# A transformer trunk on 8 cores: feed-forward weight slots loaded by twos, the first slot in three parts

## What was changed

The 126 feed-forward slots up to the last two are loaded two at a time, by 63 DMAs of 2 MiB in rows of 16 KiB, into two neighbouring buffers, when both are free. For this the weights lie in pairs in HBM, and the buffer of the gate weights becomes the fourteenth of the ring's tensor. The last two slots stay single. The DMA `opening` comes in three parts of one, one and two chunks, each followed by its own scaling on VectorE, now ahead of the multiplication of `wz`. TensorE does seven products on constants ahead, not five. The memsets of the idle cores go over a ring that is one buffer longer, 25 times and not 27.

```diff
-AWAKE = 27
+AWAKE = 25
...
+DOUBLE_FROM, DOUBLE_TO = FIRST["w_up"], len(SLOTS) - 2
+NEIGHBOURS = [(b, b + 1) for b in range(0, RING, 2)] + [LRU_LENT, H_LENT, (TMP_LENT, CTX_LENT), GLA_FREED]
+
+def is_double(s):
+    return DOUBLE_FROM <= s < DOUBLE_TO
+
 def place_slots():
     free = [(after, b if b < FIRST_BUFFER else -1, end) for b, after, end in SPANS]
-    fills, places = [0] * BUFFERS, []
+    fills, places, buffer_of = [0] * BUFFERS, [], []
     for s in range(len(SLOTS)):
         free = [f for f in free if s < f[2]]
+        if is_double(s):
+
+            if (s - DOUBLE_FROM) % 2 == 0:
+                ready = {b: after for after, b, end in free if end == len(SLOTS)}
+                after, two = min((max(ready[b] for b in two), two) for two in NEIGHBOURS)
+                free = [f for f in free if f[1] not in two] + [(s + 2, b, len(SLOTS)) for b in two]
+                fills[two[0]] += 1
+                places += 2 * [(two[0], fills[two[0]], after)]
+                buffer_of += two
+            continue
         after, b, end = min(free)
         free.remove((after, b, end))
         b %= BUFFERS
         fills[b] += 1
         places.append((b, fills[b], after))
+        buffer_of.append(b)
         free.append((s + 1, b, end))
-    return places
-
-PLACES = place_slots()
+    return places, buffer_of
+
+PLACES, BUFFER_OF = place_slots()
...
-        ring = sb("ring", [P, RING, KPS, NB])
+        ring = sb("ring", [P, RING + 1, KPS, NB])
-        gate_w = sb("gate_w", [P, 4, C_BLKS, P])
+        gate_w = ring[:, RING].rearrange("p c n -> p (c n)").rearrange("p (a g j) -> p a g j", a=4, g=C_BLKS)
...
-        opening = lru_area[:, 0:KC + HALF * (SEQ + NB)], lru_area[:, KC + HALF * (SEQ + NB):KC + 2 * HALF * (SEQ + NB)]
-        (x_a, w_a), (x_b, w_b) = ((area.take(HALF, SEQ), area.take(HALF, NB)) for _ in range(2))
+        x_and_w = area.take(KPS, SEQ + NB)
+        cuts = [0, KC + SEQ + NB, KC + 2 * (SEQ + NB), KC + KPS * (SEQ + NB)]
...
+        def two_slots(b):
+            flat = {LRU_LENT[0]: lru_area, H_LENT[0]: h_all.rearrange("p k n -> p (k n)"), TMP_LENT: gla_area,
+                    GLA_FREED[0]: gla_area[:, 2 * KPS * NB:]}.get(b)
+            if flat is None:
+                flat = ring.rearrange("p b c n -> p (b c n)")[:, b * KPS * NB:]
+            return flat[:, 0:2 * KPS * NB]
...
+                if is_double(s) and (s - DOUBLE_FROM) % 2:
+                    return
...
-                sp.dma_start(slot(s).rearrange("p c n -> p (c n)"), t[name][i]).then_inc(landed[b], 16)
-
-
-            for half in range(2):
-                sp.dma_start(opening[half], t["opening"][:, half * opening[0].shape[1]:][:, 0:opening[half].shape[1]]).then_inc(opened[half], 16)
+                if is_double(s):
+                    sp.dma_start(two_slots(b), t["doubles"][(s - DOUBLE_FROM) // 2]).then_inc(landed[b], 16)
+                else:
+                    sp.dma_start(slot(s).rearrange("p c n -> p (c n)"), t["singles"][s - DOUBLE_TO] if s >= DOUBLE_TO else t[name][i]).then_inc(landed[b], 16)
+
+
+            for i in range(3):
+                sp.dma_start(lru_area[:, cuts[i]:cuts[i + 1]], t["opening"][:, cuts[i]:cuts[i + 1]]).then_inc(opened[i], 16)
...
-            for i in range(5):
+            for i in range(7):
                 pe.matmul(ps[:, 0, 0:P], ones[:, :], ones[:, :], start=True, stop=True)
 
             def conv_input(i):
-                pe.wait_ge(xg_ready, i + 2 if i else 1)
+                if i > 0:
+                    pe.wait_ge(xg_ready, i + 3)
                 for kc in range(4 * i, 4 * i + 4):
-                    if kc == 2:
-                        pe.wait_ge(xg_ready, 2)
+                    if kc < 3:
+                        pe.wait_ge(xg_ready, kc + 1)
...
-                    for half, v in enumerate((x_a, x_b)):
-                        act.wait_ge(opened[half], 16)
-                        ins = nc.scalar.activation(x_sq[:, HALF * half:HALF * (half + 1), :], v, ACT.Square)
+                    act.wait_ge(opened[0], 16)
+                    for half in range(2):
+                        act.wait_ge(opened[half + 1], 16)
+                        ins = nc.scalar.activation(x_sq[:, HALF * half:HALF * (half + 1), :], x_and_w[:, HALF * half:HALF * (half + 1), 0:SEQ], ACT.Square)
...
-            scale_x(0)
+            scale_x(0).then_inc(xg_ready, 1)
+            dve.wait_ge(opened[1], 16)
             scale_x(1).then_inc(xg_ready, 1)
+            dve.wait_ge(opened[2], 16)
+            scale_x(2)
+            scale_x(3).then_inc(xg_ready, 1)
             dve.wait_ge(early_landed, 16)
...
+    ff = np.stack([shared[name][i] for name, i in SLOTS[DOUBLE_FROM:]])
+    del shared["w_up"], shared["w_down"]
+    n = DOUBLE_TO - DOUBLE_FROM
+    shared["doubles"], shared["singles"] = ff[:n].reshape(n // 2, 2, P, -1).transpose(0, 2, 1, 3).reshape(n // 2, P, -1), ff[n:]
```

More of the change, by code:

```diff
@@ L265, in build_program @@
         lru_slots = lru_area[:, 0:3 * KPS * NB].rearrange("p (b c n) -> p b c n", b=3, c=KPS)
-        buffers = [ring[:, b] for b in range(RING)] + [gate_w.rearrange("p a g j -> p (a g j)").rearrange("p (c n) -> p c n", c=KPS)]
+        buffers = [ring[:, b] for b in range(RING)] + [ring[:, RING]]
         buffers += [lru_slots[:, b] for b in (2, 0, 1)] + [halves[:, b] for b in range(2)]
@@ L271, in slot @@
         def slot(s):
-            return buffers[PLACES[s][0]]
+            return buffers[BUFFER_OF[s]]
+        def two_slots(b):
[4 more added lines that the diff above has]
+            return flat[:, 0:2 * KPS * NB]
         def x_chunk(kc):
-            return x_rest[:, kc - KPS, :] if kc >= KPS else (x_a, x_b)[kc // HALF][:, kc % HALF, :]
+            return x_rest[:, kc - KPS, :] if kc >= KPS else x_and_w[:, kc, 0:SEQ]
         ps = ctx.enter_context(nc.psum_tensor("ps", [P, 8, NB], F32))
@@ L309, in build_program @@
         slots_used, early_landed, late_landed, gatew_landed = (sem(n) for n in ("slots_used", "early_landed", "late_landed", "gatew_landed"))
-        opened, masks_landed, masks_used = [sem(f"opened{i}") for i in range(2)], sem("masks_landed"), sem("masks_used")
+        opened, masks_landed, masks_used = [sem(f"opened{i}") for i in range(3)], sem("masks_landed"), sem("masks_used")
         x_landed = [None] + [sem(f"x_landed{i}") for i in range(1, 4)]
@@ L448, in _ @@
                 load_slot(s)
-            sp.dma_start(gate_w[:, :, :, :].rearrange("p a g j -> p (a g j)"), t["gate_w"]).then_inc(gatew_landed, 16)
+            sp.dma_start(ring[:, RING].rearrange("p c n -> p (c n)"), t["gate_w"]).then_inc(gatew_landed, 16)
             for s in range(8, len(SLOTS)):
@@ L497, in weights @@
                 if s0 == 0 and kc < KPS:
-                    return (w_a, w_b)[kc // HALF][:, kc % HALF, :]
+                    return x_and_w[:, kc, SEQ:]
                 return slot(s0 + kc // KPS)[:, kc % KPS, :]
@@ L1148, in _ @@
             for i in range(4):
[L1149 to L1152, removed]
+                if i > 0:
+                    dve.wait_ge(x_landed[i], 16)
+                    for kc in range(4 * i, 4 * i + 4):
+                        ins = scale_x(kc)
+                    ins.then_inc(xg_ready, 1)
                 dve.wait_ge(x_squared, i + 1)
@@ L1463 @@
         x = x.T.reshape(4, KC // 4, P, SEQ).transpose(0, 2, 1, 3).reshape(4, P, -1)
-        halves = [v[:, i * n:(i + 1) * n] for i in range(2) for v, n in ((x[0], HALF * SEQ), (shared["w_in"][0], HALF * NB))]
-        opening = np.concatenate([columns_of(a["norm_mix_pre"], KC), *halves], axis=1)
+        chunks = [v[:, i * n:(i + 1) * n] for i in range(KPS) for v, n in ((x[0], SEQ), (shared["w_in"][0], NB))]
+        opening = np.concatenate([columns_of(a["norm_mix_pre"], KC), *chunks], axis=1)
         x = np.ascontiguousarray(x[1:])
```

## The computation

```python
def reference(...):
    h = rmsnorm(x, norm_mix_pre)
    aq, ak, av, bq, bk, bv, bg, zf, zb, cx, cy = split(h @ w_in)
    oc = rglru_mixer(cx, cy, ...)      # conv over tokens, then recurrences
    mixed = concat([windowed_gqa(...), gla_mixer(...), oc]) @ w_out
    x = x + rmsnorm(mixed, norm_mix_post)
    x = x + rmsnorm(cross_attention(rmsnorm(x, norm_x_pre), rmsnorm(mem, norm_mem), xq, xk, xv, xo), norm_x_post)
    h = rmsnorm(x, norm_ff_pre)
    ff = square(relu(h @ w_up)) @ w_down      # 2048 -> 8192 -> 2048
    x = x + rmsnorm(ff, norm_ff_post)
```

## Where the time went without the edit

| | |
|---|---|
| time, median of 3 | 668.57 us (667.46 to 668.74) |
| profiled execution: time, span | 669.35 us, 667.2 us (core 4) |
| spans of cores 0, 2, 4, 6 | 664.3, 666.3, 667.2, 666.3 us |
| PE, PEld, DVE, ACT busy | 605.1, 270.2, 109.7, 90.6 us |
| moved by DMA | 262.36 MB, mean 393 GB/s |
| slices of 16.7 us with least DMA after the first | 75 GB/s (100 to 117 us), 302 and 256 GB/s (150 to 183 us) |
| slices from 183 us to the last but one | 389 to 423 GB/s |
| chain that ended last | PE 67%, DMA 29%, ACT 2% |

### One profiled run, no edit

One profiled execution on the slowest core, in us unless ns is written; L12 is line 12 of the kernel. 1 busy time (PEld: TensorE's weight loads), 2 busy tenths in 40 slices (PEclk: granted clock), 3 DMA queues, 4 the chain that ended last, 5 costly groups with the idle time before them and its releaser, 6 DMA issues.

```text
span 667.2 us, 6480 instructions; the slowest of 8 cores (605.6 to 667.2 us)
## 1 busy us (share of the span) xinstructions
PE 605.1 (91%) x2818; PEld 270.2 (40%) x2818; DVE 109.7 (16%) x194; ACT 90.6 (14%) x153; POOL 6.0 (1%) x16
## 2 busy tenths in 40 slices
PE   7999999999998999999999899998777787787875
PEld 5768344578543334575533333332122121222221
DVE  4373736300402001120200200000000000000001
ACT  2024636111205112100001100000000000000000
POOL 0000000000000000000000000000000000000000
PEclk9999999998999999999999799999999999999999
DMA  8999992997699999999999999999999999999994
GB/s 316 422 421 365 394 425 75 413 417 302 256 389 420 423 420 422 419 420 421 414 422 420 422 420 421 422 420 421 422 421 420 421 422 421 420 423 421 421 420 170
DMA packets 37083, 262.36 MB, mean 393 GB/s; under 512 B 4152, under 2 KB 4160, under 8 KB 5952
## 3 DMA queue, kind: packets, MB, share of 16 engines
q1 hardware_dynamic: 36000, 257.23, 93.6%
q0 software_dynamic: 1056, 4.73, 1.8%
HBM read 261.41 MB, written 0.53 MB: 393 GB/s over the span
## 4 chain that ended last, share of the span: by engine, by line
PE 67%; DMA 29%; ACT 2%; DVE 0%; issue 0%; SPq 0%; DVEq 0%
PE ps L506 26%; PE ps L515 13%; DMA gla_area<-in_w_up 8%; PE ps L548 5%; DMA ring<-in_w_down 4%; DMA ring<-in_w_up 4%; PE ps L615 4%; DMA gate_w<-in_w_up 4%; DMA lru_area<-in_w_down 4%; DMA gate_w<-in_w_down 4%; PE ps L814 2%; PE ps L678 2%; PE ps L680 2%; PE ps L797 2%; PE ps L601 2%; PE ps L528 1%
## 5 line engine op out<-in xcount | busy, mean ns | idle before, releaser
L506 PE MATMUL ps<-ring,h 128*64 128x512 f32 x392 | 91.6, 600 | 11.8 <-DMA ring<-in_w_up 11.8
L515 PE MATMUL ps<-ring,gla_area 128*64 128x512 f32 x368 | 84.4, 598 | 8.1 <-DMA ring<-in_w_down 6.0
L506 PE MATMUL ps<-ring,gla_area 128*64 128x512 f32 x248 | 57.6, 599 | 5.0 <-DMA ring<-in_w_down 4.3
L506 PEld LDWEIGHTS ps<-ring,h 128*64 128x64 f32 x392 | 26.2, 137 | 72.8 <-issue 48.6
L515 PEld LDWEIGHTS ps<-ring,gla_area 128*64 128x64 f32 x368 | 24.6, 136 | 62.5 <-issue 41.0
L1386 DVE TENSOR_SCALAR stage<-ps,stat 128x512 f32<-128x512 f32 x8 | 6.0, 750 | 243.6 <-PE ps L506 243.6
L1103 ACT ACTIVATE gla_area<-ps 128x512 f32<-128x512 f32 x8 | 4.8, 597 | 255.4 <-PE ps L528 255.4
L506 PEld LDWEIGHTS ps<-ring,gla_area 128*64 128x64 f32 x248 | 16.4, 136 | 38.5 <-issue 29.0
L506 PE MATMUL ps<-gla_area,h 128*64 128x512 f32 x104 | 24.8, 599 | 4.0 <-DMA gla_area<-in_w_up 4.0
L506 PE MATMUL ps<-ring,h_all 128*64 128x512 f32 x128 | 28.1, 594 | 0.0
L615 PE MATMUL ps<-ring,h_all 128*128 128x512 f32 x64 | 27.8, 593 | 0.0
(11 more groups left out here) (249 smaller groups left out, 547.6 us busy)
## 6 DMA issues: line engine op xcount, KB each, us to landing
ring<-in_w_up SPq DMA_DIRECT2D x38, 1024.0 KB, 26.6
ring<-in_w_down SPq DMA_DIRECT2D x34, 1024.0 KB, 27.3
ring<-in_w_in SPq DMA_DIRECT2D x31, 1024.0 KB, 11.5
ring<-in_xv SPq DMA_DIRECT2D x12, 1024.0 KB, 20.4
ring<-in_w_out SPq DMA_DIRECT2D x11, 1024.0 KB, 14.1
ring<-in_xq SPq DMA_DIRECT2D x11, 1024.0 KB, 12.1
ring<-in_xk SPq DMA_DIRECT2D x11, 1024.0 KB, 18.4
gla_area<-in_w_up SPq DMA_DIRECT2D x11, 1024.0 KB, 26.9
```

Of the source, the lines that this page charges most:

```text
L506: mm = pe.matmul(ps[c * TOK:(c + 1) * TOK, bank, :], rows(kk), slot(s)[:, HALF * kk + c, :], start=start and kk == 0, stop=stop and kk == ...
L515: mm = pe.matmul(ps[c * TOK:(c + 1) * TOK, Y_BANK[k] + b, :], rows, slot(s)[:, HALF * b + c, :], start=start, stop=stop, tile_position=(0, ...
```

## Expected

The prediction took the DMA stream's fresh start, its rate and the tail to set the end: 668.6 - 1.7 (rate) - 1.8 (start) + 0.9 (tail) = 666.0 us, range 662.0 to 669.5 us.

## On the chip

The kernel now needs 0.97% less time.

The changed kernel takes 661.74 us (median of 4 runs, 660.91 to 661.92) against 668.02 us before on the same chip (median of 4, 666.66 to 668.74): 0.9903 of the time, interval 0.9888 to 0.9918. That is 6.3 us faster. I had predicted 2.6 us, and a lower bound of 662.0 us.

A forecast was written before the change was run, and what follows sets the result against it.

The forecast's parts named there:

- the two gains: Rate of the feed-forward stream, 1.7 us, and earlier, faster start of TensorE, 1.8 us carried to the end.
- the one loss: After the last pair lands: TensorE ends 2.8 us after the last landing instead of 1.94, 0.9 us lost.
- The end is set by when the stream starts afresh, by its rate, and by the tail: Whole kernel: DMA never pauses from 183 to 655 us; before that, TensorE holds its buffers and sets its start.
- The rate, predicted 1.7 us: Feed-forward stream: an estimated 4 ns per packet beside its bytes; half the packets gives 0.5% of 313 us.
- The start, predicted 1.8 us: First chunks: TensorE begins near 6.4 us instead of 7.44, plus about 1 us of speed; 1.8 us reaches the end.
- The tail, predicted 0.9 us lost: Kernel's end: last pair lands whole, 3.9 us of work starts then, two singles follow; 1.94 us per slot.
- The rival, loads held back where the pairs begin: Feed-forward's beginning: waiting for two neighbouring buffers may empty the queue, adding 5 us, 671 us; slower by over 0.2% 0.13.

## Afterwards

### Why the prediction was off

I named the mechanisms rightly and put the kernel on the faster side, but I made the two gains too small and the one loss too large, so that 661.74 us lies just below the range of 662.0 to 669.5 us.

**The main cause of the outcome.** Two gains of about the same size add: TensorE starts its work on x sooner and at full speed (with the new start and the old feed-forward the kernel takes 0.9945 of the time, 3.7 us less), and the feed-forward stream runs faster in rows of 16 KiB (with the new feed-forward and the old start 0.9941, 3.9 us less). Each of these ratios is uncertain by about 1.1 us, so their sum of 7.6 us doesn't contradict the 6.3 us of both together. The mean over the four working cores sums up the changed kernel: the second quarter of x starts 2.8 us sooner (15.0 us against 17.8), 126 slots gain 0.032 us each, 4.0 us, and about 0.5 us is lost where the pairs begin and end. That makes 6.3 us, and 6.3 us was measured. That they agree to a tenth is luck. The mean span of the four cores fell by 6.8 us in the two profiled runs (666.0 to 659.2 us), 0.9 us of which is a dip of the clock that two cores had before, and by 6.1 us between seven other runs of before (664.8 us) and all four of after (658.7 us).

**"The end is set by when the stream starts afresh, by its rate, and by the tail": right.** With the new start alone the rate stays 421 GB/s and the whole kernel moves by what TensorE gained in its first 15 us.

**The rate, predicted 1.7 us: mis-sized, it is 4.0 us.** The prediction drew a line through two packet sizes, one of them from a stretch of 12 us with mixed packets, and read 4 ns of fixed cost per packet. In the changed kernel a packet of 16 KiB takes 16 x 16384 B / 428 GB/s = 612 ns, and one of 8 KiB takes 311 ns, so the fixed cost is 2 x 311 - 612 = 10 ns. The step that failed is the line: an error of 1% in the rate of the 12 us window moves its fixed cost by 6 ns, and the 124 packets under 512 bytes that were left out of the count take time too. (Even its own 4 ns are 0.64% of a packet of 16 KiB and give 2.0 us, not 1.7.) With pairs of slots in rows of 8 KiB, and all else as changed, the rate was 421 GB/s and the kernel took 665.2 us, 3.5 us more: the row is what counts. The Trainium skill, DMA: Bandwidth & Descriptors, in its section on measured bandwidth, has about 10.5 ns a packet. That is the shortest time of a 4 KB load issued from GpSimd divided by its 64 packets, and not an engine's cost beside the bytes, so these traces don't test it.

In the steady stream the landings that TensorE waits for come every 2.447 us a slot instead of every 2.486, worth 4.9 us for 126 slots. With the landings that came late the spacing is 2.4665 us instead of 2.4985, worth 4.0 us: in the changed kernel one pair near 630 us landed 1.2 to 1.5 us behind its turn on each core. The cause of these is open.

**The start, predicted 1.8 us: mis-sized.** I allowed 1 us for the earlier begin, 1 us for the speed, and a little less than all of it at the end. It is 2.8 us over the four cores, all of which reached the end. The begin came at 6.2 us instead of 7.7, so 1.5 us. The rest is speed: the first 32 instructions took 8.1 to 8.6 us, 8.4 on average, instead of 9.6. (Before, on core 4, some 14 of the 32 ran at half pace, not all of them, as the prediction has it.) On core 0 TensorE stood idle for 0.93 us of them, as the third part of the opening was scaled only at 10.4 us. With the new start alone they took 7.2 to 7.9 us, and the start gave 3.6 us; some of the difference is chance, as the code of the start is the same.

The speed has two sources that overlap. Seven constants ahead of the old opening shorten the gap from 2.0 to 1.0 us and bring full speed at about 11 us instead of 14 on core 4, for 1.4 us of the kernel. The new opening with only five constants has a gap of 0.6 us and takes 662.3 us, within noise of the changed kernel's 661.7. The granted clock in the profile's rows is 1.00 (2.4 GHz) in all of these stretches, at half speed too, so it doesn't show this; the count of instructions in a window does. The trace's record of the clock begins only with the full level, and the rows print 1.00 for what lies ahead of it. On core 4 it begins at 13.7 us before, at 10.5 us with seven constants ahead of the old opening, at 6.3 us with the new start alone, and at 7.5 us in the changed kernel, where the pace of the products doubles. The Trainium skill, TensorE: Matmul & The Clock Gate, part 1, says that "the default state is throttled, and activity releases the throttle"; by that rule products near the start run at 1.2 instead of 2.4 GHz. The halved pace and the place where the record of 2.4 GHz begins agree; the rows of the granted clock don't show it.

**The tail, predicted 0.9 us lost: about 0.2 us.** I took 1.94 us for each slot. That is the duration of a slot's products standing alone. Behind one another they overlap, and four slots take 7.09 us (646.72 to 653.81 us), not 7.76. With singles at the new pace the end would have been 2 x 2.47 + 1.94 = 6.9 us behind the same landing.

**The rival, loads held back where the pairs begin: there, but small.** The timeline of the sync queue (core 4) shows the last `xo` slot issued, then a pause until two neighbours are free. The kernel after:

```profile
321.49 0.33 SPq L468 DMA_DIRECT2D ring<-in_xo  x1
330.07 3.76 SPq L466 DMA_DIRECT2D ring<-in_doubles  x2
337.68 0.33 SPq L466 DMA_DIRECT2D h_all<-in_doubles  x1
```

and the new start alone, with single slots:

```profile
322.37 0.33 SPq L436 DMA_DIRECT2D ring<-in_xo  x1
324.09 0.33 SPq L436 DMA_DIRECT2D gate_w<-in_w_up  x1
325.81 0.33 SPq L436 DMA_DIRECT2D ring<-in_w_up  x1
```

The first feed-forward DMA is issued 8.6 us behind the last of `xo` instead of 1.7 us. The queue holds enough work to bridge this: from 320 to 340 us the four cores move 400 GB/s on average instead of 407, which is 0.3 us.

**What chance added.** On core 4, the slowest of the profiled run of before, the second quarter starts 3.5 us sooner, and at 172 us TensorE is 5.2 us ahead; 1.7 us of that is the dip of the granted clock to 0.85 from 150 to 160 us, which only some cores of some runs show.

### What to carry to other kernels

Where a stream of weights bounds a stage, take the cost of a packet from a long window with one packet size, and check the gain of a new size on the spacing of the landings that the consumer waits for. In the steady stream it was 1.6%, as the mean rate says; with the few landings that came late it was 1.3%. Time that TensorE gains in its first products can reach the end in full, if it holds the buffers that a later stream waits for; so it pays to bring a small first part early and to leave no gap between products on constants and the first real ones. Durations of groups that stand alone must not be added for groups that follow one another.

### What the runs showed of the hardware that was not expected

- A DMA of 2 MiB took 50 us from issue to landing in the middle of the feed-forward, one of 1 MiB 27 us. Divided by the spacing of the landings (4.93 and 2.50 us) both mean some 10 or 11 DMAs in flight at a time. For 2 MiB the eleven pairs of buffers alone would set that number; for 1 MiB there were 23 buffers, so something else did, and the runs don't show what.
- TensorE's products ran at half their pace for over 6 us near the start (core 4, 7.4 to 13.7 us before) while the rows had a granted clock of 1.00: the record of the clock begins only at 13.7 us.
- A single landing can come 0.5 to 1.5 us late in a stream whose other landings keep their spacing mostly within 0.05 us; ahead of the two looked at here, an "instruction" packet of 16 KiB had moved.
- Seven constants instead of five, 0.85 us more of work for TensorE, made the kernel 1.4 us faster with nothing else changed.
